# One burst of small matmuls in a chunked RWKV-7 recurrence: sixteen of one tile shape become twelve of two shapes

## The chip, the core and the metric

The kernel runs on one core of one Trainium2 chip. The metric is the device time of one launch in microseconds (us). Three runs of the kernel before the change gave 2457.23, 2459.13 and 2464.49 us; the median is 2459.13.

## What is computed

One layer of a hybrid diffusion backbone over 2048 latent tokens and 256 context tokens, width 1024. A normalised, modulated input is projected once, and the columns feed four mixers (gMLP gating, neighbourhood attention, a bidirectional RWKV-7 recurrence, centred pooling), which are merged and projected out. The change lies in the recurrence. Cut to what matters:

```python
def wkv7_scan(r, w, k, v, a, b, s0, reverse):
    def step(S, inp):
        r_t, w_t, k_t, v_t, a_t, b_t = inp
        sa = jnp.einsum('bhvk,bhk->bhv', S, a_t)
        S = S * w_t[:, :, None, :] + sa[..., :, None] * b_t[..., None, :] + v_t[..., :, None] * k_t[..., None, :]
        return S, jnp.einsum('bhvk,bhk->bhv', S, r_t)
```

It runs over 2304 tokens in both directions, for 4 heads of 64 channels.

## The kernel before

Everything is float32. The kernel runs its stages one after the other: the front stage (the projection), the local part of the recurrence, the chain over chunks, attention and pooling, the merge and the output.

The local part, `recurrence_local_stage`, cuts the tokens into chunks of 64 (`CH`) and takes four chunks of one direction as a **unit**: 9 blocks of 256 tokens (`NBLK`), two directions each, 18 units. Channels lie on the partitions, two heads of 64 in each group of 128. Each unit inverts sixteen 64x64 triangular matrices (2 pairs of chunks `g`, 2 channel groups `m`, 2 heads `q`, 2 chunks `c` of a pair) by five levels of products. Nearly every product is therefore a burst of 16 small matmuls, each with 64 rows and 64 columns of weights, in the order `tiles` (g, m, q, c). Which half of the partitions a matmul reads and which half of PSUM it writes depends on `q` and `c`, so that four successive ones use the four quarters of the PE array.

In a float32 matmul the profile has two records of weight load and two of matmul for each one in the program: a burst of 16 shows as x32.

TensorE's program for a unit is `unit(u, more)`, a loop over levels v = 1 to 5. A level computes G (weights `m_b`, moving `inv`), then what `beside(v)` puts beside it, then X and Z (from `inv_g` and `inv_t`), then what `between(v)` puts behind them. ScalarE copies X and Z out of PSUM after each level, VectorE masks G. The burst that is changed is in `between(4)`: it turns the A rows of `AR` (tile `a_r_hat`) by a matmul with the identity `i64` and signals "A."; in the trace it is the burst `rw_ps<-ident,a_r_hat`. Behind it on TensorE come level 5's G burst (`inv,m_b`), the burst for `MV.` (`v_rows,m_k`) and the four transposes of `norm_columns` (L1419). All matmuls of this stage but the transposes are recorded by one helper, so they have line L1380; they are told apart by their tiles.

Who follows "A.": ScalarE copies it into `WI` (L1360) and, in program order behind it, runs `exps` for the next unit (L1304, L1305, L1308, results "EI", "EN", "tot"). VectorE's `hats` of the next unit needs "tot" for its first product of `AR` (L1144) and, for direction 0 alone, first needs the transposes of `norm_columns` for `kk` (L1140). `hats` ends with B (L1152), and TensorE's `first_scores` of the next unit (`a_r_hat,b_hat`) waits for B. `MV.` and the masked G of level 5 lead to Z5, W and the outputs of the unit.

The unit of direction 1 prepares a new block (direction 0 of the next block, with norms); the unit of direction 0 prepares direction 1 of its own block. The units are called d=1 and d=0 below.

Of the kernel before, what the change touches and what calls it, by code (L numbers as in the profile page):

```python
# [21 lines left out]
P = 128  # L22
# [8 lines left out]
CH = 64  # L31
# [770 lines left out]
class Results:  # L802
# [12 lines left out]
    def done(self, ins, result):  # L815
        assert self.names[self.n % self.each] == result, (self.names[self.n % self.each], result)
        self.n += 1
        ins.then_inc(self.sem, 1)
# [52 lines left out]
def recurrence_local_stage(nc, t, s, chain):  # L871
# [8 lines left out]
    with ExitStack() as ctx:  # L880
# [11 lines left out]
        AR, Rk = sb("a_r_hat", [P, 2, 2, RB]), sb("r_hat_kept", [P, 2, 2, RB])  # L892
# [12 lines left out]
        run1, i64, J = sb("scan_keep", [P, 2, RB]), sb("ident_64", [P, CH]), s["heads"]  # L905
# [7 lines left out]
        ps = ctx.enter_context(nc.psum_tensor("rw_ps", [P, 8, BLK], F32))  # L913
# [465 lines left out]
        def _(pe):  # L1379
            mm = lambda o, l, r, start=True, stop=True: T.matmul(o, l, r, start=start, stop=stop)  # L1380
            half = lambda h: slice(h * CH, (h + 1) * CH)
            tok = lambda g, c: slice(g * P + c * CH, g * P + (c + 1) * CH)
# [5 lines left out]
            def go():  # L1388
                pe.sem_inc(pe_go, 1)
# [54 lines left out]
            def unit(u, more):  # L1444
# [33 lines left out]
                def between(v):  # L1478
                    if v == 3:
                        if more:  # L1480
                            prep_a.after(pe, u, "ta1", -1)
                            prep_v.after(pe, u, "mix5", -1)
                        go()
                        for g in range(2):
                            for p in range(2):
                                at = g * 256 + p * P
                                last = mm(ps[:, 6, at:at + P], zf[:, 4 + p, g * P:(g + 1) * P], chain["centre"][:])
                        done(last, "V.")
                    if v == 4:
                        main_a.after(pe, u, "V.")  # L1490
                        go()
                        for g in range(2):
                            for m in range(2):
                                at = (g * 2 + m) * CH
                                for q in range(2):
                                    for c in range(2):
                                        last = mm(ps[half(q ^ c), 6 + q, at:at + CH], AR[half(q), 0, m, tok(g, c)], i64[half(q), :])
                        done(last, "A.")

                for v in range(1, 6):  # L1500
# [5 lines left out]
                    for g, m, q, c in tiles:  # L1506
                        at = (g * 2 + m) * CH
                        x = X0[half(c), q, g, m, :] if v == 1 else X[half(c), q, g, m, :]
                        last = mm(ps[z(v, q, c), 2 + at_z(v, q, c), at:at + CH], MB[half(c), q, g, m, :], x)
# [11 lines left out]
                    if v < 5:  # L1521
                        for g, m, q, c in tiles:
                            at, j = (g * 2 + m) * CH, at_z(v, q, c)
                            last = mm(ps[half(c), 4 + q, at:at + CH], Z[z(v, q, c), j, g, m, :], G[z(v, q, c), j, g, m, :])
                        done(last, f"X{v}.")
                    for g, m, q, c in tiles:
                        at, j = (g * 2 + m) * CH, at_z(v, q, c)
                        last = mm(ps[z(v + 1, q, c), at_z(v + 1, q, c), at:at + CH], G[z(v, q, c), j, g, m, :], Z[z(v, q, c), j, g, m, :])
                    done(last, f"Z{v}.")
                    between(v)  # L1530
                if more:
                    prep_v.after(pe, u, "bt", -1)
# [4 lines left out]
                for g, m, q, c in tiles:  # L1537
                    at = (g * 2 + m) * P
                    last = mm(ps[half(c), q, at:at + P], Z[z(6, q, c), q, g, m, :], WI[z(6, q, c), q, g, m, :])
# [5 lines left out]
                for g in range(2):  # L1545
                    for m in range(2):
                        for part in range(3):
                            for q in range(2):
                                for c in range(2):
                                    at = g * P + m * CH  # L1550
# [5 lines left out]
                                    else:  # L1556
                                        last = mm(o_y, Vt[half(c), g, m * P + q * CH:m * P + (q + 1) * CH], MK[half(c), q, g, m, 1, :], start=False)
# [5 lines left out]
                for g in range(2):  # L1563
                    for m in range(2):
                        at = g * 256 + m * CH
                        for part in range(3):
                            for q in range(2):
                                for c in range(2):
# [7 lines left out]
                                    else:  # L1576
                                        last = mm(o_q, Kt[half(c), g, ch], Vt[half(c), g, ch], start=False)
# [1470 lines left out]
```

## Time and profile before

| | |
|---|---|
| median of three runs | 2459.13 us |
| the profiled execution, its own time | 2464.49 us |
| its span, first to last instruction | 2462.8 us |
| TensorE matmul busy | 2264.2 us, 92% |
| VectorE busy | 1552.1 us, 63% |
| ScalarE busy | 1010.0 us, 41% |
| local part of the recurrence, first scores to last products | about 1307 to 1793 us |

A row of the timeline merges neighbouring instructions of one kind: start, length, engine, line, operation, output<-inputs, shape, count, and in brackets how long the engine stood idle before it and what released it. In a matmul's row the first shape (64*64) is rows by columns of the weights, the second (64x64) partitions by moving columns. The ends of matmuls are modelled, their starts are recorded, so a burst can start before the row ahead of it ends.

### The profile page before, as it was taken

The page shows a single profiled execution, that of the slowest core. Times are in us where ns is not written, and L with a number is a line of the kernel's source. Part 1 is how long each engine was busy: PE and PEld are TensorE (multiplying, and loading weights), DVE is VectorE, ACT ScalarE, POOL GpSimd, SP SyncE. Part 2 cuts the span into 40 slices and gives each one's busy share as a digit, 9 for nine tenths or more (in the row PEclk, how much of TensorE's full clock was granted, in tenths as well). Part 3 has the DMA queues.
Part 4 walks back from the last instruction along what each step waited for, and adds up shares of the span by engine and source line. Part 5 has one row for each costly group of instructions (what it writes and reads, how often), then busy time and mean ns, then how long its engine had stood idle before and what let it go on. Part 6 is the DMA issues. An engine that isn't in the chain of part 4 may idle for free. (4 is left out here: it accounts for less than half of the span.)

```text
span 2462.8 us, 66347 instructions
## 1 busy us (share of the span) xinstructions
PE 2264.2 (92%) x26630; PEld 1855.1 (75%) x26630; DVE 1552.1 (63%) x2611; ACT 1010.0 (41%) x1734; POOL 265.3 (11%) x335
## 2 busy tenths in 40 slices
PE   4999999999899999999947899999888899899998
PEld 2788878888678887888836777777757576688887
DVE  5756666666865456665635777777456676856754
ACT  5444234444542123445424545555333666411111
POOL 0000000000000000000031222222115663000000
PEclk8999999999999999999978999999988899999999
DMA  7344333333242333333330111110069522834542
GB/s 239 98 136 125 118 95 108 109 124 102 92 131 91 98 107 98 103 112 117 110 101 25 32 41 32 32 56 17 19 210 322 112 99 91 287 115 171 197 152 88
DMA packets 250305, 277.75 MB, mean 113 GB/s; under 512 B 30682, under 2 KB 174170, under 8 KB 247642
## 3 DMA queue, kind: packets, MB, share of 16 engines
q1 hardware_dynamic: 245306, 266.95, 33.8%
q10 hardware_dynamic: 4576, 8.40, 0.9%
q8 instruction: 70, 1.15, 0.2%
q0 software_dynamic: 320, 0.98, 0.2%
q14 instruction: 33, 0.27, 0.0%
HBM read 184.66 MB, written 91.62 MB: 112 GB/s over the span
## 5 line engine op out<-in xcount | busy, mean ns | idle before, releaser
L715 PE MATMUL proj_ps<-h_hi,w_hi 128*128 128x512 f32 x1656 | 650.1, 393 | 28.4 <-DVE h_lo L465 20.7
L716 PE MATMUL proj_ps<-h_lo,w_hi 128*128 128x512 f32 x1656 | 647.2, 391 | 0.0
L717 PE MATMUL proj_ps<-h_hi,w_lo 128*128 128x512 f32 x1656 | 646.7, 391 | 0.0
L318 ACT CAST w_hi<-w_raw 128x512 fp32r<-128x512 f32 x420 | 255.1, 621 | 695.6 <-PE proj_ps L717 362.1
L715 PEld LDWEIGHTS proj_ps<-h_hi,w_hi 128*128 128x128 f32 x1656 | 312.6, 189 | 98.7 <-issue 27.1
L717 PEld LDWEIGHTS proj_ps<-h_hi,w_lo 128*128 128x128 f32 x1656 | 312.4, 189 | 65.8
L716 PEld LDWEIGHTS proj_ps<-h_lo,w_hi 128*128 128x128 f32 x1656 | 312.8, 189 | 63.2
L482 DVE TENSOR_TENSOR w_lo<-w_raw,w_hi 128x512 fp32r<-128x512 f32 x420 | 283.2, 689 | 44.2 <-ACT w_hi L318 43.9
L498 DVE TENSOR_TENSOR z_slots<-proj_ps,x_rows 128x512 f32<-128x512 f32 x174 | 120.2, 691 | 171.5 <-PE proj_ps L717 169.4
L498 DVE TENSOR_TENSOR x_rows<-proj_ps,x_rows 128x512 f32<-128x512 f32 x116 | 80.1, 691 | 109.7 <-PE proj_ps L717 103.7
L1010 POOL MEMSET rpb_padded<- 60x127 f32 x1 | 0.2, 197 | 1262.6 <-POOLq L89 1262.6
L1200 DVE TENSOR_TENSOR inv_g<-rw_ps,level_masks 128x512 f32<-128x512 f32 x90 | 62.0, 689 | 97.0 <-PE rw_ps L1380 96.6
L2893 PE MATMUL late_ps<-late_lo,mw_hi 128*128 128x512 f32 x252 | 98.7, 392 | 0.0
L1327 ACT COPY inv<-rw_ps 128x512 f32<-128x512 f32 x72 | 42.2, 586 | 136.0 <-PE rw_ps L1380 136.0
L494 DVE COPY x_rows<-proj_ps 128x512 f32<-128x512 f32 x58 | 40.0, 690 | 73.6 <-PE proj_ps L717 73.6
L2482 DVE CUSTOM_DVE_ANT_0 scores<-na_ps,bias_windows 128x768 f32<-128x768 f32 x64 | 61.3, 957 | 34.7 <-issue 25.8
L2438 ACT ACTIVATE late_rows<-scores,softmax_stats 128x768 f32<-128x768 f32 x64 | 60.1, 939 | 52.1 <-DVE softmax_stats L2485 52.1
L2935 PE MATMUL late_ps<-wo_hi,y_hi 128*128 128x512 f32 x208 | 81.3, 391 | 0.0
L2936 PE MATMUL late_ps<-wo_lo,y_hi 128*128 128x512 f32 x208 | 81.0, 389 | 0.0
L2937 PE MATMUL late_ps<-wo_hi,y_lo 128*128 128x512 f32 x208 | 80.9, 389 | 0.0
L332 ACT ACTIVATE z_slots<-z_slots 128x512 f32<-128x512 f32 x128 | 70.6, 621 | 14.1 <-DVE z_slots L498 9.0
L1380 PE MATMUL rw_ps<-inv_g,inv_t 64*64 64x64 f32 x2304 | 59.9, 226 | 9.8 <-issue 6.1
(380 smaller groups left out, 4063.7 us busy)
## 6 DMA issues: line engine op xcount, KB each, us to landing
w_raw<-in_w_in SPq DMA_DIRECT2D x240, 256.0 KB, 3.0
scratch_gatesT<-z_slots SPq DMA_DIRECT2D x128, 256.0 KB, 2.7
late_rows<-scratch_gatesT SPq DMA_DIRECT2D x64, 512.0 KB, 4.5
scratch_zT<-z_slots SPq DMA_DIRECT2D x108, 256.0 KB, 2.4
ada<-in_ada_w SPq DMA_DIRECT2D x4, 2048.0 KB, 15.3
late_rows<-scratch_zT SPq DMA_DIRECT2D x4, 2048.0 KB, 11.4
late_rows<-scratch_branchT SPq DMA_DIRECT2D x16, 512.0 KB, 5.3
late_rows<-in_x SPq DMA_DIRECT2D x16, 512.0 KB, 5.2
```

Source lines behind the costliest of these rows:

```text
L318: A.copy(wh[:, i, :, :], raw[:, q, :, :]).then_inc(w_hi, 1)
L332: A.activation(zs[:, q, :], zs[:, q, :], ACT.Sigmoid).then_inc(gated, 1)
L482: V.tensor_tensor(wl[:, i, :, :], raw[:, W_SOURCE[i], :, :], wh[:, i, :, :].bitcast(F32), ALU.subtract).then_inc(w_lo, 1)
L498: V.tensor_tensor(to, ps[:, BANK[n], :], part[:, {1: 0, 3: 0, 4: 2, 5: 0, 6: 1}[n], :], ALU.add).then_inc(ev, 1)
L715: T.matmul(out, wh[:, i, k, :], hi[:, o, k, :], start=(first and k == 0), stop=False, skip_group_check=not first)
L716: T.matmul(out, wh[:, i, k, :], lo[:, o, k, :], start=False, stop=False, skip_group_check=not first)
L717: last = T.matmul(out, wl[:, i, k, :], hi[:, o, k, :], start=False, stop=(k == 3), skip_group_check=not first)
L1200: done(V.tensor_tensor(eights(G[:]), ps[:, 2:4, 0:256].rearrange("p q (k t) -> p q k t", t=CH), mask, ALU.mult), f"G{v}.")
L2893: T.matmul(o, hi, b_lo[:, i % 2, k, :], start=False, stop=False)
L2935: T.matmul(o, y_hi[:, k, rows], wo_hi[:, k, cols], start=(k == 0), stop=False)
L2936: T.matmul(o, y_hi[:, k, rows], wo_lo[:, k, cols], start=False, stop=False)
L2937: last = T.matmul(o, y_lo[:, k, rows], wo_hi[:, k, cols], start=False, stop=(k == KT - 1))
```

## The change

In `between(4)` the first head's two matmuls of a pair of chunks (q = 0, c = 0 and 1) are put into one: its weights are the 128 columns of both chunks, and it writes all 128 partitions of bank 6. The second head's two (q = 1) stay as they are, since they write the halves in the opposite order, in bank 7. The values and the places they are written to are the same. Nothing else is touched.

```diff
                         for g in range(2):
                             for m in range(2):
                                 at = (g * 2 + m) * CH
-                                for q in range(2):
-                                    for c in range(2):
-                                        last = mm(ps[half(q ^ c), 6 + q, at:at + CH], AR[half(q), 0, m, tok(g, c)], i64[half(q), :])
+                                mm(ps[:, 6, at:at + CH], AR[half(0), 0, m, g * P:(g + 1) * P], i64[half(0), :])
+                                for c in range(2):
+                                    last = mm(ps[half(1 - c), 7, at:at + CH], AR[half(1), 0, m, tok(g, c)], i64[half(1), :])
                         done(last, "A.")
```

## Rows read from the trace of the kernel before

**Rows 1.** The page, busy time of the bounding engine: busy us, share, instructions.
```profile
PE 2264.2 (92%) x26630; PEld 1855.1 (75%) x26630; DVE 1552.1 (63%) x2611; ACT 1010.0 (41%) x1734; POOL 265.3 (11%) x335
```

**Rows 2.** Busy time by stretch: one d=1 unit, one d=0 unit of the recurrence.
```profile
core 0: us, PE busy (x) PEld busy (x) DVE busy (x) ACT busy (x) POOL busy (x), PEclk, DMA share, GB/s
1498.00:1524.20 26.20, 23.62 (x870) 20.21 (x870) 19.97 (x45) 15.48 (x34) 4.85 (x5) 1.00 0.18 55
1524.20:1550.50 26.30, 23.77 (x881) 20.48 (x883) 18.37 (x32) 14.53 (x32) 7.50 (x6) 1.00 0.06 20
```

**Rows 3.** Timeline of TensorE in the d=1 unit, levels 2 and 4.
```profile
1502.24 0.69 PE L1380 MATMUL rw_ps<-inv,m_b 64*64 64x64 f32 x32 [0.30 <-ACT inv L1327]
1502.87 1.13 PE L1380 MATMUL rw_ps<-tanh_w_lo,lora 64*128 64x256 f32 x4
1503.93 0.66 PE L1441 MATMUL rw_ps<-ident,b_hat 128*128 128x128 f32 x4
1504.51 0.69 PE L1380 MATMUL rw_ps<-inv_g,inv_t 64*64 64x64 f32 x32
...
1511.08 1.05 PE L1380 MATMUL rw_ps<-heads,kk_sq 128*128 128x2 f32 x8
...
1512.97 0.67 PE L1380 MATMUL rw_ps<-inv_t,inv_g 64*64 64x64 f32 x32
1513.45 0.69 PE L1380 MATMUL rw_ps<-ident,a_r_hat 64*64 64x64 f32 x32
1513.97 0.69 PE L1380 MATMUL rw_ps<-inv,m_b 64*64 64x64 f32 x32
...
1515.06 0.66 PE L1419 MATMUL rw_ps<-ident,kk_norm_rows 128*128 128x128 f32 x4
```

**Rows 4.** By tile: duration ns min/median/max, first and last start us.
```profile
L1380 PE MATMUL rw_ps<-ident,a_r_hat x576: 218/218/260, 1328.7 to 1780.4; 64*64 64x64 f32 x192
L1380 PE MATMUL rw_ps<-a_r_hat,b_hat x576: 266/269/470, 1307.4 to 1754.4; 64*64 64x128 f32 x192
```
**Rows 5.** The same view, another tile.
```profile
L1380 PE MATMUL rw_ps<-heads,kk_sq x144: 251/251/371, 1296.8 to 1746.6; 128*128 128x2 f32 x144
```

**Rows 6.** Timeline of the chain stage, TensorE: eight records over two quarters.
```profile
1824.61 0.45 PE L1869 MATMUL chain_ps<-states,chunk_p 64*64 64x64 f32 x8
1824.99 0.66 PE L1891 MATMUL chain_ps<-gm_w_t,norm_rows 128*64 128x128 f32 x8
```

**Rows 7.** Timeline of the d=0 unit, all engines, behind "A.".
```profile
1539.73 0.65 PE L1380 MATMUL rw_ps<-ident,a_r_hat 64*64 64x64 f32 x32
1539.99 0.59 ACT L1327 COPY inv_t<-rw_ps 128x512 f32<-128x512 f32 x1
...
1540.47 0.60 ACT L1360 COPY w_in_rows<-rw_ps 128x512 f32<-128x512 f32 x1
...
1542.00 0.21 ACT L1308 COPY chunk_decay<-e_padded 128x8 f32 x1
...
1542.33 0.69 DVE L1144 TENSOR_TENSOR a_r_hat<-z_mixed,e_padded 128x512 f32<-128x512 f32 x1 [0.57 <-ACT chunk_decay L1308]
```

**Rows 8.** Who waited for "tot" in the whole run (us, times).
```profile
  DVE a_r_hat L1144: 4.5, 8
```

**Rows 9.** Timeline of the d=1 unit, all engines, behind "A.".
```profile
1514.20 0.60 ACT L1360 COPY w_in_rows<-rw_ps 128x512 f32<-128x512 f32 x1
...
1515.33 0.68 DVE L1200 TENSOR_TENSOR inv_g<-rw_ps,level_masks 128x512 f32<-128x512 f32 x1
...
1515.93 0.67 DVE L1140 TENSOR_TENSOR kk_unit<-kk_raw,rw_ps 128x512 f32<-128x512 f32 x1
1516.52 0.68 DVE L1144 TENSOR_TENSOR a_r_hat<-z_mixed,e_padded 128x512 f32<-128x512 f32 x1
...
1519.76 1.10 PE L1380 MATMUL rw_ps<-a_r_hat,b_hat 64*64 64x128 f32 x32 [0.86 <-DVE b_hat L1152]
```

**Rows 10.** Timeline of the first and of the last unit, TensorE, behind "A.".
```profile
1331.07 0.46 PE L1380 MATMUL rw_ps<-inv,m_b 64*64 64x64 f32 x16 [1.36 <-issue]
```
```profile
1782.96 0.51 PE L1380 MATMUL rw_ps<-v_rows,m_k 64*64 64x64 f32 x19 [1.60 <-issue]
```

## The prediction

> **What bounds the kernel now.** I read the page first: TensorE is busy for 92% of the span [rows 1], so the place of the change on TensorE matters more than on any other engine. Then busy time by stretch: in the recurrence a unit takes 26.2 to 26.3 us, of which TensorE is busy for 23.6 to 23.8 at the full granted clock, VectorE for 18 to 20 [rows 2]. The bursts of first scores, 18 of them, start from 1307.4 to 1754.4 us [rows 4], so a unit takes 447 / 17 = 26.3 us all through. Then the timeline of one unit of each kind. The reader is to see three things in it.
>
> First, what a burst of one shape costs beside another of the same shape. From the Z burst of level 4 to the changed burst it is 0.48 us from start to start, from there to G of level 5 it is 0.52 [rows 3]. Each has 32 records, so a record costs 0.015 us, although one record lasts 0.218 [rows 4]. That works only because four quarters of the array take turns and neighbouring bursts overlap: the changed burst begins 0.19 us before the burst ahead has ended (1512.97 + 0.67 = 1513.64 against 1513.45).
>
> Second, what happens where the shape of the weights changes. G of level 2 (64\*64) ends at 1502.93 and the 64\*128 burst begins at 1502.87. That one ends at 1504.00 and the 128\*128 transposes begin at 1503.93. These end at 1504.59 and the next 64\*64 burst begins at 1504.51 [rows 3]. In the chain stage 64\*64 ends at 1825.06 and 128\*64 begins at 1824.99 [rows 6]. Whatever the two shapes are, the new one begins 0.06 to 0.08 us before the modelled end of the old one and no sooner. I read it as TensorE letting the old shape run out before it takes the new one, and use 0.07 below.
>
> Third, what waits behind the changed burst. In a d=0 unit it ends at 1540.38 and ScalarE starts the copy of it at 1540.47; ScalarE's copy of Z before that ends at 1540.58 by its row, so the two are level. Three activations later "tot" ends at 1542.21, and VectorE, idle for 0.57 us for it, starts its first hat at 1542.33 [rows 7]. That wait stands 8 times in the run, for 9 d=0 units [rows 8]. From there VectorE works without a gap to B, and TensorE stands idle for B (0.86 us in the unit whose row is shown) [rows 9]. So nothing between "A." and the next unit's first scores has slack in a d=0 unit.
>
> **The change, part by part.** It removes 4 of 16 matmuls in each of 18 units, 72 in all. At 0.015 us a record that is 8 x 0.015 = 0.12 us a unit. It adds no wait, DMA or copy. What it does add is changes of shape: for each of the four (g, m) one 64\*128 matmul and then two of 64\*64. The burst ahead is 64\*64 and so is the one behind, so there are four switches into the wide shape and four out of it per unit, where there were none.
>
> The new burst, step by step:
>
> - It starts at the end of Z less 0.07: 1513.64 - 0.07 = 1513.57, where the old one started at 1513.45.
> - A wide matmul is two records, each with 128 columns of weights to load. No row has 64\*128 with 64 moving columns. The nearest in weights is the 128\*128 burst with only 2 moving columns: 8 records in 1.05 us [rows 3], one lasts 0.251 [rows 5], so they follow each other by (1.05 - 0.25) / 7 = 0.114. Two records last 0.25 + 0.114 = 0.365. For 64 instead of 2 moving columns I add 0.05, the difference between 128 and 64 columns of a 64\*64 record (0.269 and 0.218) [rows 4]: 0.415, and 0.35 until the next shape can start.
> - The two 64\*64 matmuls are four records over two quarters. The chain stage has eight of these in 0.45 us [rows 6], that is (0.45 - 0.218) / 7 = 0.033 apart; four last 0.218 + 3 x 0.033 = 0.32, and 0.25 until the next shape.
> - Four wide steps, three narrow ones and the last narrow one in full: 1513.57 + 4 x 0.35 + 3 x 0.25 + 0.32 = 1516.04, against an end at 1513.45 + 0.69 = 1514.14. "A." comes 1.90 us later. G of level 5 has the same shape as the last pair and follows it as before, so everything behind it on TensorE is late by the same 1.90.
>
> TensorEngine Tiling (Array Packing) in the Trainium skill, Key Properties, says that changing the tiling mode, and not merely the tile, drains TensorE. That rule speaks against this change, and the starts at the four switches quoted above agree with it.
>
> Bounds for the 1.90. Below: a wide pair of records costs no more than a 64\*64 pair (0.218 + 0.033 = 0.25, step 0.18), which gives 1513.57 + 0.72 + 0.75 + 0.32 = 1515.36, late by 1.22. Above: the overlap of 0.07 isn't had in such short pieces, which gives 1513.64 + 4 x 0.415 + 4 x 0.32 = 1516.58, late by 2.44. I take 1.90, since each of its terms is a row close in shape.
>
> **From the burst to the time.** Eight d=0 units: "A." is followed one to one by the copy, "tot", the hats, B and the first scores, 8 x 1.90 = 15.2 us. The 0.86 of TensorE's idle time doesn't absorb it, since that is a wait for B, which moves too.
>
> Eight d=1 units: the transposes of L1419 end at 1515.72 [rows 3] and VectorE takes them at 1515.93 [rows 9]. ScalarE took its operand 0.09 after the end of a burst [rows 7]; with that, 0.12 of the gap is slack. The masked G of level 5 (1515.33) and "tot" have more. So 1.78 each, 8 x 1.78 = 14.2 us. With no slack it would be 15.2.
>
> The first unit and the last: right behind the burst TensorE stands still for 1.36 and 1.60 us with nothing that the profile shows [rows 10], which I take for instructions that arrive late. If they arrive at a fixed time, they absorb most of the delay (0.3 to 0.5 us is left); if the delay adds, it is 1.90. I take 1.0 each, 2.0 in all.
>
> Sum: 15.2 + 14.2 + 2.0 = 31.4 us. On the profiled execution's own 2464.5 us that is 2495.9. That execution was the slowest of the three; on the median of 2459.1 it is 2490.5, which I give. The bounds of the burst carried through: 8 x 1.22 + 8 x 1.10 = 18.6, so 2477.7; 8 x 2.44 + 8 x 2.32 + 2 x 2.44 = 43.0, so 2502.1.
>
> **The rivals.** *Different halves don't wait for each other.* The wide matmul reads partitions 0 to 63 and the narrow ones 64 to 127; no row shows two shapes in a row that have no partitions in common. If they overlap, the two wide records per (g, m) set the pace, eight at 0.114 = 0.91 us where the burst took about 0.49: late by 0.42. That gives 8 x 0.42 + 8 x 0.30 = 5.8 us, the first and last units' stalls taking theirs: 2464.9. Against it speaks that all shapes seen wait alike; for it, that in all of them the two did share partitions. TensorE: Matmul & The Clock Gate in the Trainium skill, Part 3, says that a weight load overlaps running matmuls where the row groups differ; by that rule this rival would hold, and no row here shows it for unlike shapes.
>
> *Not slower.* TensorE's pace per record is what costs, and twelve matmuls are simply fewer than sixteen: 0.12 us less per unit, 2.2 us in all at most. Almost none of it would reach the end, since ScalarE's copy stands behind its copy of Z (to 1540.58) [rows 7] whenever "A." comes: 2457 to 2459. It decides from the point where eight switches together cost less than 0.12 us, 0.015 each. The switches shown cost 0.11 to 0.12 in lost overlap alone (0.19 or 0.17 against 0.07).
>
> *The switch is paid in one direction alone.* Then a pair saves 0.15, about the time from the last start of a piece to the next shape (0.218 - 0.07): late by 1.30, 8 x 1.30 + 8 x 1.18 + 1 = 20.8 us, 2479.9. It lies within the bounds of the forecast and counts with it.
>
> **How the numbers follow.** The forecast with both its bounds 0.78; halves that overlap 0.12; not slower 0.08; something costlier than the upper bound 0.02. The likeliest case's own range is 2478 to 2502. Alone it leaves out 2 in 10 and its own tails, so the range reaches down to the next case, 2464, and up to 2502. A change of 0.3%, 7.4 us, is about what a measurement of this kernel can tell from no change, the three runs being that far apart. Slower by over 0.3%: 0.78 + 0.02 and, of the overlapping halves, 0.05, since 5.8 us is near that bound: 0.85. Within it: 0.13. Faster: 0.02, as even the whole burst's gain doesn't amount to 7.4 us.
>
> **What would show it.** In the changed kernel's timeline between the Z burst of level 4 and G of level 5 there should be four rows of 64\*128 x2 and four of 64\*64 x4, in turn, 0.35 and 0.25 apart, some 2.4 us from first start to G. A unit should take 28.0 to 28.2 us instead of 26.3, the waits for B should stay at 0.9, and stages before and after should stand as they are. If the wide and the narrow rows overlap, or the stretch is about 0.9 us, the second case holds. I am wrong on the price, not on the cause, if the pieces alternate without overlap but at other distances; wrong on the path if the burst grows by 1.9 and the unit doesn't.

## The result and the profile after

The changed kernel takes 2500.15 us (median of four runs, 2496.94 to 2504.48), the kernel before 2458.18 (four runs, 2455.18 to 2464.49). The ratio is 1.0169, with a 95% interval of 1.0142 to 1.0195: slower by 42 us. The forecast was 2490.5 in a range of 2464 to 2502, so the side and the range held, and the size was 10 us short. Its profiled execution took 2505.59 us with a span of 2503.9; before it was 2462.8. That difference, 41.1 us, is what is taken apart below.

By tile, the first scores and the changed burst of the changed kernel (ns min/median/max, first and last start):

```profile
L1380 PE MATMUL rw_ps<-a_r_hat,b_hat x576: 269/269/473, 1306.9 to 1798.6; 64*64 64x128 f32 x192
...
L1380 PE MATMUL rw_ps<-ident,a_r_hat x432: 218/267/472, 1328.0 to 1825.9; 64*128 64x64 f32 x72, 64*64 64x64 f32 x72
```

From the first record of the first scores to the last one it is 491.7 us, against 447.0 in [rows 4]: 44.7 us more, so what lies before and behind gave back some 3.6. The median record of the changed burst lasts 0.267 us instead of 0.218, and some last 0.472.

Three neighbouring stretches of TensorE's timeline in a d=0 unit, cut so narrowly that single pieces of the burst show:

```profile
1388.48 0.34 PE L1380 MATMUL rw_ps<-inv_t,inv_g 64*64 64x64 f32 x9
1388.75 0.43 PE L1380 MATMUL rw_ps<-ident,a_r_hat 64*128 64x64 f32 x2
...
1389.11 0.69 PE L1380 MATMUL rw_ps<-ident,a_r_hat 64*64 64x64 f32 x6
```

Z ends at 1388.82 and the first wide piece begins 0.07 before that. The wide piece (one matmul, 2 records) ends at 1389.18 and the narrow one (two matmuls, 4 records) begins at 1389.11, again 0.07 before, although the one reads partitions 0 to 63 and the other 64 to 127. The third row holds that narrow piece and the next wide one: it ends at 1389.80, so the next wide piece began at 1389.80 - 0.43 = 1389.37. A wide piece takes 0.36 us to the next shape and a narrow one 0.26.

The same unit with all engines, behind Z, to be read against [rows 7]:

```profile
1388.17 0.65 PE L1380 MATMUL rw_ps<-inv_t,inv_g 64*64 64x64 f32 x32
...
1388.75 2.50 PE L1380 MATMUL rw_ps<-ident,a_r_hat 64*128 64x64 f32 x22
...
1391.09 0.23 PE L1380 MATMUL rw_ps<-ident,a_r_hat 64*64 64x64 f32 x2
...
1391.36 0.59 ACT L1360 COPY w_in_rows<-rw_ps 128x512 f32<-128x512 f32 x1 [1.87 <-PE rw_ps L1380]
...
1392.89 0.19 ACT L1308 COPY chunk_decay<-e_padded 128x8 f32 x1
...
1393.21 0.69 DVE L1144 TENSOR_TENSOR a_r_hat<-z_mixed,e_padded 128x512 f32<-128x512 f32 x1 [0.60 <-ACT chunk_decay L1308]
...
1396.45 0.40 PE L1380 MATMUL rw_ps<-a_r_hat,b_hat 64*64 64x128 f32 x5 [0.91 <-DVE b_hat L1152]
```

The burst lasts 1391.32 - 1388.75 = 2.57 us (0.65 before). ScalarE now stands idle for 1.87 us until it ends. Behind that everything has the old distances: copy to "tot" 1.53 (before 1.53), "tot" to the first hat 0.13 after its end, first hat to first scores 3.24 (before 3.25), and TensorE still waits for B (0.91, before 0.87). The chain moved as a whole.

A d=1 unit whose clock stayed full, to be read against [rows 9]:

```profile
1648.32 2.50 PE L1380 MATMUL rw_ps<-ident,a_r_hat 64*128 64x64 f32 x22
...
1651.42 0.69 DVE L1200 TENSOR_TENSOR inv_g<-rw_ps,level_masks 128x512 f32<-128x512 f32 x1 [1.27 <-PE rw_ps L1380]
...
1651.76 0.65 PE L1419 MATMUL rw_ps<-ident,kk_norm_rows 128*128 128x128 f32 x4
...
1652.44 0.69 DVE L1140 TENSOR_TENSOR kk_unit<-kk_raw,rw_ps 128x512 f32<-128x512 f32 x1 [0.33 <-PE rw_ps L1419]
...
1656.29 1.10 PE L1380 MATMUL rw_ps<-a_r_hat,b_hat 64*64 64x128 f32 x32 [1.17 <-DVE b_hat L1152]
```

VectorE now waits 0.33 us for the transposes behind the burst, where it had no wait. TensorE's wait for B grew from 0.86 to 1.17: the masked G of level 5 (L1200) starts 0.53 us behind the end of the burst (1651.42 - 1650.89) instead of 1.19 (1515.33 - 1514.14, [rows 9]), and TensorE is sooner done with what stands ahead of the first scores. That the one causes the other is argued, not shown. The unit runs from first scores at 1628.32 to those at 1656.29, 27.97 us; the d=0 unit after it ends at 1684.06, 27.77. Before, a d=1 unit took 26.18 and a d=0 unit 25.82. So 1.79 and 1.95 us more, 9 x 1.95 + 8 x 1.79 = 31.9 us between first and last first scores.

Of the other 12.8 of the 44.7 us, some 11.6 are in later units: in five d=1 units of 29.63 to 30.32 us, like the one below, and in five d=0 units of 28.14 to 28.35 us, each behind a d=1 unit of this kind. The rest is in the first two units, whose waits for instructions differ from execution to execution.

```profile
1415.36 0.69 PE L1380 MATMUL rw_ps<-inv_g,inv_t 64*64 64x64 f32 x32 [0.35 <-DVE kk_norm_sq L1119]
...
1416.45 3.00 PE L1380 MATMUL rw_ps<-ident,a_r_hat 64*128 64x64 f32 x22
...
1419.26 1.05 PE L1380 MATMUL rw_ps<-inv,m_b 64*64 64x64 f32 x28
...
1421.20 1.11 PE L1419 MATMUL rw_ps<-ident,kk_norm_rows 128*128 128x128 f32 x4
```

And busy time by stretch (engines' busy us, then the granted clock, DMA share, GB/s):

```profile
1388.70:1417.00 28.30, 26.05 (x877) 22.02 (x868) 20.09 (x43) 17.91 (x40) 4.44 (x5) 1.00 0.17 51
1417.00:1418.00 1.00, 1.00 (x12) 0.79 (x10) 0.93 (x4) 0.19 (x1) 0.00 (x0) 1.00 0.00 0
1418.00:1425.00 7.00, 7.00 (x114) 4.94 (x112) 3.63 (x7) 2.90 (x6) 0.61 (x1) 0.51 0.00 0
```

Within the burst, the granted clock falls from 2.4 to 1.2 GHz and stays there for some 7 us; four transposes last 1.11 us instead of 0.65. The unit takes 29.74 us (1396.45 to 1426.19), 1.77 more than one of full clock, and the next 28.21, 0.44 more, although the clock is full again there; why that one is longer is not shown. In this execution the clock fell in 7 of the 18 changed bursts, the first unit's and those of six d=1 units. In the kernel before it fell in none of the 18: it reads 1.00 through both units of [rows 2]. But its last unit, which has no next unit's work beside it and where TensorE stands idle for 10 us, has a mean granted clock of 0.78:

```profile
1753.50:1792.70 39.20, 28.93 (x1040) 26.57 (x1040) 10.62 (x20) 9.13 (x18) 1.83 (x2) 0.78 0.05 17
```

The mean granted clock of a whole execution is on record for those without a profile too: 0.958 in the profiled one, 0.963 to 0.967 in the four that the median is taken from. Those four had probably fewer falls.

### The profile page after: what moved, and what is told of

Read it like the earlier page. It is cut to its first block and busy times, and to the rows that moved or that the text cites. A ratio compares the mean times of both kernels' runs of the same rounds, so it can differ in the third digit from the quotient of the medians.

```text
span 2503.9 us, 66059 instructions
## 1 busy us (share of the span) xinstructions
PE 2317.8 (93%) x26486; PEld 1892.4 (76%) x26486; DVE 1554.3 (62%) x2611; ACT 1012.0 (40%) x1734; POOL 262.8 (10%) x335
## 5 line engine op out<-in xcount | busy, mean ns | idle before, releaser
L715 PE MATMUL proj_ps<-h_hi,w_hi 128*128 128x512 f32 x1656 | 649.7, 392 | 27.6 <-DVE h_lo L465 19.8
L1200 DVE TENSOR_TENSOR inv_g<-rw_ps,level_masks 128x512 f32<-128x512 f32 x90 | 62.1, 690 | 131.0 <-PE rw_ps L1380 130.5
```

The lines of the kernel that those rows point to most:

```text
L715: T.matmul(out, wh[:, i, k, :], hi[:, o, k, :], start=(first and k == 0), stop=False, skip_group_check=not first)
L1200: done(V.tensor_tensor(eights(G[:]), ps[:, 2:4, 0:256].rearrange("p q (k t) -> p q k t", t=CH), mask, ALU.mult), f"G{v}.")
```

## The experiments

Each stands beside its own runs of the kernel before on the same chip (medians 2460.33 for the first four, 2460.41 for the others). "Clean" is a unit without a fall of the clock.

**wide_first**: the same twelve matmuls, the four wide ones first.

```diff
                         for g in range(2):
                             for m in range(2):
                                 at = (g * 2 + m) * CH
                                 mm(ps[:, 6, at:at + CH], AR[half(0), 0, m, g * P:(g + 1) * P], i64[half(0), :])
+                        for g in range(2):
+                            for m in range(2):
+                                at = (g * 2 + m) * CH
                                 for c in range(2):
                                     last = mm(ps[half(1 - c), 7, at:at + CH], AR[half(1), 0, m, tok(g, c)], i64[half(1), :])
```

> The same twelve matmuls as in the changed kernel, but all four wide ones first and the eight narrow ones behind them, so one switch into the wide shape and one out of it instead of four and four. If the switches are what costs: wide records 0.111 us apart once running (8 of them, about 1.15 us with the first), then 16 narrow ones (0.7 us), less 0.07 between them: the burst lasts about 1.7 to 1.8 us instead of the changed kernel's 2.56 at full clock, 'A.' is about 1.2 us later than before, and the time is 18 to 22 us above before plus what the clock takes. If it is the wide shape itself that costs, whatever stands beside it, the order makes no difference: burst 2.56 us, time as the changed kernel, about 42 us above before.

Measured: 2481.25 us, ratio 1.0084 (1.0062 to 1.0107), 21 us above before. Its timeline on TensorE:

```profile
1519.81 1.54 PE L1380 MATMUL rw_ps<-ident,a_r_hat 64*128 64x64 f32 x18
1521.13 0.27 PE L1380 MATMUL rw_ps<-inv,m_b 64*64 64x64 f32 x1
1521.18 0.28 PE L1380 MATMUL rw_ps<-ident,a_r_hat 64*64 64x64 f32 x3
...
1521.30 0.22 PE L1380 MATMUL rw_ps<-ident,a_r_hat 64*64 64x64 f32 x1
1521.36 0.52 PE L1380 MATMUL rw_ps<-inv,m_b 64*64 64x64 f32 x23
```

The burst lasts from 1519.81 to 1521.52, 1.71 us, clean units 26.91 and 27.11. The same matmuls with two switches instead of eight cost half as much, as expected. The burst is 2.57 - 1.71 = 0.86 us shorter for six switches less, of the 1.92 us that the change added: what costs is mostly the switching, the rest is the wide pieces' own pace. The clock fell in 3 of 18 bursts.

**dense_five**: the old burst, five times over.

```diff
+                        for again in range(5):
-                        for g in range(2):
+                            for g in range(2):
...
```

> The old burst of sixteen 64x64 matmuls, repeated five times in place, so 'A.' is late by four times 0.47 = 1.88 us, as in the changed kernel, but TensorE is dense all the while and never changes shape. If the changed kernel's extra 13 us over the forecast come from the granted clock falling in its sparse pieces, this one has no such falls: units of d=0 about 27.7 us and of d=1 about 28.0 us all through, granted clock of the stretch as before, about 31 us above before. If lateness alone (another spacing of the units) makes the clock fall, it falls here too, and the time is about 42 us above before.

Measured: 2495.4 us (2487.65 to 2499.16), ratio 1.0144 (1.0121 to 1.0167). Timeline, then busy time by stretch:

```profile
1524.98 0.68 PE L1380 MATMUL rw_ps<-inv_t,inv_g 64*64 64x64 f32 x32
1525.45 2.54 PE L1380 MATMUL rw_ps<-ident,a_r_hat 64*64 64x64 f32 x160
1527.78 0.68 PE L1380 MATMUL rw_ps<-inv,m_b 64*64 64x64 f32 x32
```

```profile
1480.00:1580.00 100.00, 91.38 (x3544) 79.25 (x3538) 68.46 (x129) 54.34 (x116) 23.30 (x21) 1.00 0.13 39
```

A burst of 160 records now lasts as long as the changed kernel's 24. Units take 27.6 and 27.8 us, close to the changed kernel's clean ones, first scores to last 477.6 us (30.6 above before), and there is no fall in any burst. The times alone don't part the two cases, since 35 us lies between their numbers and the runs spread over 12; the profile does, for its own execution, the fastest of the four: lateness made no fall there. The other three have a mean granted clock of 0.965 to 0.970 (0.971 in the profiled one), within the 0.962 to 0.971 of the kernel before beside them, which speaks against many falls in them and doesn't exclude a few.

**all_wide**: eight wide matmuls; the second head's two chunks land in each other's place, so the result is not the right one.

```diff
-                                mm(ps[:, 6, at:at + CH], AR[half(0), 0, m, g * P:(g + 1) * P], i64[half(0), :])
-                                for c in range(2):
-                                    last = mm(ps[half(1 - c), 7, at:at + CH], AR[half(1), 0, m, tok(g, c)], i64[half(1), :])
+                                for q in range(2):
+                                    last = mm(ps[:, 6 + q, at:at + CH], AR[half(q), 0, m, g * P:(g + 1) * P], i64[half(q), :])
```

> Both heads' pairs as wide matmuls, eight of 64x128 in one shape, alternating between the lower and the upper partitions; the second head's two chunks land in each other's place, so this part of the computation is changed. Two switches in a unit. If like shapes on different halves overlap as the narrow ones do, the 16 records come in pairs 0.111 us apart and the burst lasts about 1.2 to 1.3 us, 'A.' is about 0.7 us late and the time 10 to 14 us above before. If wide records never overlap, they follow each other by 0.111, the burst lasts 2.1 us, and the time is 23 to 27 us above before, with a clock fall perhaps more.

Measured: 2469.55 us, ratio 1.0040 (1.0028 to 1.0052), 9 us above before.

```profile
1518.04 0.68 PE L1380 MATMUL rw_ps<-inv_t,inv_g 64*64 64x64 f32 x32
1518.65 1.11 PE L1380 MATMUL rw_ps<-ident,a_r_hat 64*128 64x64 f32 x16
1519.69 0.69 PE L1380 MATMUL rw_ps<-inv,m_b 64*64 64x64 f32 x32
```

16 records in 1.11 us: with the last one's 0.27 taken off, (1.11 - 0.27) / 15 = 0.056 apart, half the 0.114 of the key sums. Like shapes on different halves of the partitions do overlap. The burst and the time came out a little under what was expected of this case (1.2 to 1.3 us, 10 to 14 us). Units 26.31 and 26.67, no fall in a burst. TensorE: Matmul & The Clock Gate in the Trainium skill, Part 3, says that matmuls placed on different row groups run concurrently. This run agrees for one shape throughout, and the changed kernel's 0.07 at every switch shows that it doesn't reach over a change of shape.

**twelve_narrow**: twelve of the sixteen old matmuls; the turning of the second chunk of each pair is left out for the first head.

```diff
                                 for q in range(2):
                                     for c in range(2):
+                                        if (q, c) != (0, 1):
-                                        last = mm(ps[half(q ^ c), 6 + q, at:at + CH], AR[half(q), 0, m, tok(g, c)], i64[half(q), :])
+                                            last = mm(ps[half(q ^ c), 6 + q, at:at + CH], AR[half(q), 0, m, tok(g, c)], i64[half(q), :])
```

> Only narrow matmuls, twelve instead of sixteen; the turning of the second chunk of each pair for the first head is left out. It prices the four matmuls that the change saves. If the copy of 'A.' stands behind the copy of Z anyway, nothing reaches the end: units within 0.05 us of before, time within 2 us of before. If the pace per matmul counts, 0.12 us a unit, 2.2 us in all, still within what the runs can tell.

Measured: 2462.65 us, ratio 1.0008 (0.9996 to 1.0019).

```profile
1513.50 0.68 PE L1380 MATMUL rw_ps<-inv_t,inv_g 64*64 64x64 f32 x32
1513.97 0.67 PE L1380 MATMUL rw_ps<-ident,a_r_hat 64*64 64x64 f32 x24
1514.50 0.69 PE L1380 MATMUL rw_ps<-inv,m_b 64*64 64x64 f32 x32
```

24 records last 0.67 us, where 32 last 0.69, and from the start of Z to the start of G it is 1.00 us as in [rows 3]. Taking a quarter of the matmuls away takes away nothing even on TensorE. I read it as the three quarters of the array still in use setting the pace, while the fourth stands empty. The saving that one would hope for from fewer matmuls was not there to begin with.

**changed_again**: the changed kernel, unedited, profiled a second time.

> The changed kernel once more, for a second profile of it. The burst should again last 2.56 us where the clock is full, and clean units take 27.7 us (d=0) and 28.0 us (d=1). If the clock's falls belong to the changed burst, there are again several units in which the burst lasts 3 us or more and the unit 29.6 or more; if they were an accident of one execution, there are none or one, and the recurrence is 13 us shorter.

Measured: 2504.49 us (2499.21 to 2508.53), ratio 1.0174 (1.0157 to 1.0191). By tile:

```profile
L1380 PE MATMUL rw_ps<-a_r_hat,b_hat x576: 268/269/471, 1307.8 to 1795.8; 64*64 64x128 f32 x192
```

488.0 us from first to last. The clock fell in 6 of 18 bursts, all of them d=1 units; clean units are 27.96 and 27.77. The falls belong to the kernel, their number varies. In all nine executions on record the changed kernel's mean granted clock is 0.958 to 0.967; in the 26 of the kernel before that stand beside the experiments it is 0.962 to 0.972.

**two_of_four**: new form for the first pair of chunks, old form for the second.

```diff
-                                mm(ps[:, 6, at:at + CH], AR[half(0), 0, m, g * P:(g + 1) * P], i64[half(0), :])
-                                for c in range(2):
-                                    last = mm(ps[half(1 - c), 7, at:at + CH], AR[half(1), 0, m, tok(g, c)], i64[half(1), :])
+                                if g == 0:
+                                    mm(ps[:, 6, at:at + CH], AR[half(0), 0, m, g * P:(g + 1) * P], i64[half(0), :])
+                                for q in range(1 - g, 2):
+                                    for c in range(2):
+                                        last = mm(ps[half(q ^ c), 6 + q, at:at + CH], AR[half(q), 0, m, tok(g, c)], i64[half(q), :])
```

> The new form for the first pair of chunks alone (two wide matmuls, four switches), the old form for the second, so fourteen matmuls. By the price per switch and piece: two wide pieces 0.36, one narrow one 0.26, and the last narrow pair runs straight into the eight old matmuls, 0.57: the burst lasts 1.55 us, 'A.' is 1.0 us late, clean units take 26.8 (d=0) and 27.0 us (d=1), and the time is 16 to 18 us above before plus what clock falls take. If most of the cost were paid once per burst (its first switch), it would be near wide_first or above, 22 us or more.

Measured: 2482.78 us, ratio 1.0096 (1.0080 to 1.0113), 22 us; units 26.75 and 26.94.

```profile
1519.00 1.49 PE L1380 MATMUL rw_ps<-ident,a_r_hat 64*128 64x64 f32 x26
1520.28 0.27 PE L1380 MATMUL rw_ps<-inv,m_b 64*64 64x64 f32 x2
1520.33 0.23 PE L1380 MATMUL rw_ps<-ident,a_r_hat 64*64 64x64 f32 x2
```

From 1519.00 to 1520.56 it is 1.56 us, with 1.55 expected from the price of each piece, and the units came out as expected too. The price adds up piece by piece. The time is some 5 us above the 16 to 18 that were expected, and its interval of 20 to 28 us leaves them out; one burst of 18 had a fall, and where the rest comes from is not shown.

**wait_for_z**: the old burst with TensorE idle ahead of it.

```diff
+                        main_a.after(pe, u, "Z4.")
+                        go()
                         for g in range(2):
```

> The old burst, but held back until ScalarE has copied Z of level 4, so TensorE stands idle for 0.9 us just ahead of it and 'A.' is 0.9 us late. On the path this is 8 x 0.9 + 8 x 0.8 + 1 = 15 us. If any pause of about a microsecond there is enough for the clock to fall, units of 28 us and more appear and the time is 22 us or more above before; if it takes the long sparse stretch of the alternating pieces, there is no fall and it stays at 15 us.

Measured: 2477.32 us, ratio 1.0076 (1.0059 to 1.0093), 17 us. One of its units with a fall:

```profile
1519.18 0.68 PE L1380 MATMUL rw_ps<-inv_t,inv_g 64*64 64x64 f32 x32
1520.67 1.13 PE L1380 MATMUL rw_ps<-ident,a_r_hat 64*64 64x64 f32 x32 [0.81 <-ACT inv_t L1327]
1521.55 1.10 PE L1380 MATMUL rw_ps<-inv,m_b 64*64 64x64 f32 x32
```

Units 26.80 and 26.97 where clean; the clock fell in 3 of 18 bursts, all d=1. The time lies between the two that were expected (15 us, and 22 or more), and the profile has some falls: they can come with a pause of 0.81 us there, though the burst never changes shape.

**filled**: the changed kernel with a dense old burst put where level 4 waits for the norms, ahead of X4.

```diff
                     if v == 4 and more:
                         key_sums(u, -1)
+                    if v == 4:
+                        main_a.after(pe, u, "V.")
+                        go()
+                        for g in range(2):
+                            for m in range(2):
+                                at = (g * 2 + m) * CH
+                                for q in range(2):
+                                    for c in range(2):
+                                        mm(ps[half(q ^ c), 6 + q, at:at + CH], AR[half(q), 0, m, tok(g, c)], i64[half(q), :])
```

> The changed kernel with the old burst of sixteen narrow matmuls put once more where level 4 waits for the key norms (behind the key sums; what it writes is written again by the changed burst). It costs up to 0.48 us in a d=0 unit and 0.13 in a d=1 unit, where TensorE stood idle for 0.35: about 5 us. If the falls of the clock need that pause ahead of the sparse pieces, they go away and the time is about 36 us above before, some 6 us less than the changed kernel for more work. If the alternating pieces alone bring them, they stay and the time is about 47 us above before.

Measured: 2495.12 us (2491.55 to 2498.24), ratio 1.0147 (1.0130 to 1.0164), 9.4 us faster than changed_again (2499.21 to 2508.53) on the same chip, with 288 matmuls more. Timeline, then busy time by stretch:

```profile
1415.39 1.05 PE L1380 MATMUL rw_ps<-heads,kk_sq 128*128 128x2 f32 x8
1416.38 0.69 PE L1380 MATMUL rw_ps<-ident,a_r_hat 64*64 64x64 f32 x32
...
1417.93 2.50 PE L1380 MATMUL rw_ps<-ident,a_r_hat 64*128 64x64 f32 x22
...
1421.37 0.64 PE L1419 MATMUL rw_ps<-ident,kk_norm_rows 128*128 128x128 f32 x4
```

```profile
1480.00:1580.00 100.00, 90.93 (x3236) 77.85 (x3236) 68.15 (x129) 51.36 (x110) 21.89 (x20) 1.00 0.13 39
```

The changed burst is untouched and as long as ever, yet in this execution no burst sees a fall; the clock falls only in the last unit, behind its burst. D=1 units take 28.00, as the clean ones of the changed kernel, d=0 units 28.24. The other executions agree: the mean granted clock is 0.969 to 0.971 in all four, against 0.958 to 0.964 in the four of changed_again. So the changed burst alone didn't bring falls once the wait ahead of it was filled.

How much of the 9.4 us comes by the clock is not settled. From first to last first scores this profile has 483.2 us, against 488.0 and 491.7 in the two of the changed kernel, 4.8 and 8.5 less. But its last unit, from the first scores to the last product of the stage, is shorter too, 32.6 us against 39.5 and 37.8, and there TensorE's waits for instructions differ: one of 3.6 and 3.9 us in the changed kernel's two profiles is missing here.

## Why the prediction was right in its side and short in its size

- *A new shape waits for the old one to run out.* Shown. Every switch in the changed burst begins 0.07 us before the modelled end of the piece ahead, into the wide shape and out of it, over different partitions too; so the third rival, a price in one direction alone, fell as well. wide_first and two_of_four bear out the price of the pieces. TensorEngine Tiling (Array Packing) in the Trainium skill, Key Properties, says that a change of tiling mode drains TensorE; these runs agree with it.
- *Halves that overlap* (the second rival) fell with that; it holds only within one shape (all_wide).
- *Wide piece 0.415 and 0.35, narrow piece 0.32 and 0.25.* Measured 0.43 and 0.36, 0.33 and 0.26. With eight pieces the copy of "A." on ScalarE comes 1391.36 - 1388.17 = 3.19 us after the start of Z, before 1540.47 - 1539.27 = 1.20 by the trace: 1.99 late against a forecast of 1.90.
- *D=0 units one to one:* 1.95 measured, 1.90 forecast. *D=1 units with 0.12 of slack:* 1.79 against 1.78; the slack was rather 0.2. The wait for B, forecast to stay at 0.9, did so in d=0 units (0.91) and rose to 1.17 in d=1 units. The length of a unit, 28.0 to 28.2 us, was forecast too high (27.77 and 27.97): the 26.3 it started from is an average that takes in the two long first units (28.1 and 28.2), where the others take 25.82 and 26.18.
- *The saving of 0.12 us a unit by fewer records* was wrong, and with it the working of the rival "not slower". A record's 0.015 us is an average over four quarters in turn; twelve_narrow shows that leaving out one quarter's records shortens nothing (0.67 for 0.69 us). It was costed as a term that helps little, and left out of the sum; it is worth nothing.
- *The missing term.* This is the step that failed: the sum carried every duration at the full clock and had no term for the clock. It fell in 7 bursts of the profiled execution and in 6 of the other. In the first, 9.2 of the 44.7 us are the excess of five d=1 units with a fall, and 2.4 that of the d=0 units behind such units. On that execution the forecast was 2495.9 and the time 2505.59, 9.7 us more. The median of the other four, 10 us above its own forecast, can't be split in this way: with their higher mean clock the falls' share in them was probably smaller. Busy time doesn't show the thin stretch: just before the fall, from 1417 to 1418, TensorE reads as busy throughout (1.00 of 1.00 us), yet with 12 records, where the d=1 unit of [rows 2] has 870 in 26.2 us, 33 per us.
- *The first and last unit at 1.0 each* can't be judged: their stalls on instructions came at other places and with other lengths in each execution. The first took 2.6 us more than before in one profile, with a fall, and 0.4 in the other, without; the last took 1.4 less in the one (37.8 against 39.2) and 0.3 more in the other.

What stays open: why the falls choose d=1 units, and why some of them and not others of the same length, is only argued. They have a further wait of 0.35 us for the norms ahead of X4, and with that wait filled the falls were gone. But the filler also lengthened the d=0 units and so changed the spacing of the bursts, and a run that fills another place or changes the spacing alone was not made.

## What to carry to other kernels

Where a burst of small matmuls runs on the quarters of the array in turn, count what each quarter has to do, not the matmuls: fewer and larger ones of another shape save nothing and pay at each change of shape. Here a piece of one or two matmuls between two changes of shape took 0.36 or 0.26 us, against 0.03 for a matmul in the stream. If two shapes must be mixed, put all of one shape together (21 us instead of 42), and look at the granted clock of a thin stretch as well as at its length.

## What was not expected of the hardware

- More work went with a faster kernel: 288 more matmuls in filled, 2495.12 against 2504.49 us, with the granted clock at 2.4 GHz in every unit but the last. Part of the gain lies in the last unit, where its cause is not shown.
- One pause of 0.81 us ahead of an otherwise dense burst (wait_for_z) was followed by the clock at 1.2 GHz in 3 of 18 units; in the profile of dense_five, with a burst of the same length as the changed one but dense, it stayed at 2.4 GHz in all 18 bursts.
- Wide records on alternating halves of the partitions run 0.056 us apart on average (all_wide), those on the same half 0.11 (wide_first), and a narrow one on the other half doesn't start before 0.07 us from the end of the wide one.
